# The loop over the expert heads written out on all five engines

**Profile.** One profiled execution on the slowest core, in us unless ns is written; L12 is line 12 of the kernel. 1 busy time (PEld: TensorE's weight loads), 2 busy tenths in 40 slices (PEclk: granted clock), 3 DMA queues, 4 the chain that ended last, 5 costly groups with the idle time before them and its releaser, 6 DMA issues.

```text
span 2172.8 us, 26301 instructions
## 1 busy us (share of the span) xinstructions
PE 1806.6 (83%) x7490; PEld 1095.8 (50%) x7490; DVE 1527.7 (70%) x3151; ACT 984.3 (45%) x2371; POOL 902.1 (42%) x646
## 2 busy tenths in 40 slices
PE   5999997488788788787889999874888888788886
PEld 5868996344244244332458699863343343343332
DVE  5895385676877876867758934846777777778765
ACT  5447443344444444444444464442444444444443
POOL 1016765134344444344410176832444444444462
PEclk9999999789999999999999999986999999999999
DMA  4334443199999999999933443514999999999997
GB/s 179 116 129 137 153 165 126 65 422 421 422 422 422 422 422 422 422 421 420 395 107 116 135 151 132 184 47 178 421 421 421 422 422 422 422 422 422 419 412 299
DMA packets 103429, 655.95 MB, mean 302 GB/s; under 512 B 11440, under 2 KB 11440, under 8 KB 35504
## 3 DMA queue, kind: packets, MB, share of 16 engines
q0 software_dynamic: 73728, 536.90, 59.5%
q1 hardware_dynamic: 29616, 117.98, 15.9%
HBM read 652.74 MB, written 2.10 MB: 301 GB/s over the span
## 4 chain that ended last, share of the span: by engine, by line
PE 19%; DVE 11%; DMA 11%; issue 3%; ACT 2%; DVEq 2%; POOL 2%; ACTq 0%; POOLq 0%
DMA arena<-in_table,idx 11%; PE psum L545 8%; PE psum L404 3%; DVE psum L1313 2%; PE psum L405 2%; PE psum L406 2%; POOL arena L352 1%; PE psum L403 1%; DVE arena L1504 1%; ACT gates L1064 1%; DVE xn L1117 1%; PE psum L416 1%; DVE arena L1471 0%; ACT small L1061 0%; PE psum L719 0%
## 5 line engine op out<-in xcount | busy, mean ns | idle before, releaser
L545 PE MATMUL psum<-arena,gates 128*128 128x512 f32 x2048 | 1004.1, 637 | 264.6 <-ACT gates L1064 263.9
L352 POOL DMA_INDIRECT arena<-in_table,idx x512 | 600.3, 1173 | 815.2 <-PE psum L545 602.9
L1313 DVE CUSTOM_DVE_ANT_0 psum<-arena,xn 128x1024 f32<-128x1024 f32 x512 | 631.7, 1234 | 290.1 <-DMA arena<-in_table,idx 258.0
L545 PEld LDWEIGHTS psum<-arena,gates 128*128 128x128 f32 x2048 | 387.3, 200 | 848.6 <-ACT gates L1064 485.4
L371 POOL TENSOR_TENSOR w_lo<-ring,w_hi 128x1024 fp32r<-128x1024 f32 x112 | 290.9, 2613 | 352.7 <-ACT w_hi L881 352.2
L1059 ACT ACTIVATE small<-small 128x1 f32<-128x1 f32 x512 | 102.7, 201 | 558.8 <-DVE small L1313 558.3
L404 PE MATMUL psum<-h_hi,w_hi 128*128 128x256 f32 x800 | 240.4, 300 | 3.0 <-DVE h_lo L1163 2.9
L405 PE MATMUL psum<-h_lo,w_hi 128*128 128x256 f32 x800 | 226.7, 283 | 0.0
L406 PE MATMUL psum<-h_hi,w_lo 128*128 128x256 f32 x800 | 226.6, 283 | 0.0
L1064 ACT ACTIVATE gates<-const,small 128x128 f32<-128x128 f32 x512 | 205.6, 402 | 36.4 <-issue 0.9
L881 ACT ACTIVATE w_hi<-ring 128x1024 fp32r<-128x1024 f32 x112 | 118.0, 1065 | 115.8 <-PE psum L406 93.1
(11 more groups left out here) (299 smaller groups left out, 2123.3 us busy)
## 6 DMA issues: line engine op xcount, KB each, us to landing
ring<-in_units SPq DMA_DIRECT2D x176, 512.0 KB, 3.5
zs<-in_wq SPq DMA_DIRECT2D x16, 1024.0 KB, 8.9
arena<-in_table,idx POOLq DMA_INDIRECT x512, 12.8
par<-in_par SPq DMA_DIRECT2D x2, 799.0 KB, 6.4
arena<-in_mem SPq DMA_DIRECT2D x1, 1024.0 KB, 6.5
x<-in_x SPq DMA_DIRECT2D x1, 1024.0 KB, 8.6
memT_scratch<-arena SPq DMA_DIRECT2D x1, 1024.0 KB, 5.0
uT<-in_g_ffn SPq DMA_DIRECT2D x2, 512.0 KB, 6.0
```

Of the source, the lines that this page charges most:

```text
L352: pool.indirect_dma_start(out=rows[:, k % SLOTS, :], out_offset=None, in_=table_d, in_offset=bass.IndirectOffsetOnAxis(ap=idx[:, tt, k:k + ...
L545: m = nc.tensor.matmul(M[2 * tt + half][:, :], diag[:, k % 4, :], rows[:, k % SLOTS, D + half * HALF:D + (half + 1) * HALF], start=(first ...
L1313: V.tensor_tensor_reduce(out=junk, in0=rows[:, s, 0:D], in1=xn[:, tt, :], scale=1.0, scalar=0.0, op0=ALU.mult, op1=ALU.add, accum_out=act_ ...
```

**Starting point.**

- median of 3 runs: 2178.55 us (2168.74 to 2180.14)
- the profiled execution: 2174.57 us, span 2172.8 us
- instructions: 26301
- TensorE busy: 1806.6 us (83%)
- VectorE busy: 1527.7 us (70%)
- ScalarE busy: 984.3 us (45%)
- GpSimd busy: 902.1 us (42%)
- DMA: 655.95 MB, mean 302 GB/s
- instruction packets: q8: 45 with 0.74 MB; q14: 40 with 0.33 MB

**Task.**

```python
def peer_ffn(h, wq, k1, k2, u, v):          # 8 heads, top 16 of 128 x 128 experts
    q = (xb @ wq).reshape(t, 8, 2, 128)
    s1 = einsum('thd,kd->thk', q[:, :, 0], k1); s2 = einsum('thd,kd->thk', q[:, :, 1], k2)
    v1, i1 = top_k(s1, 16); v2, i2 = top_k(s2, 16)
    cand = v1[..., :, None] + v2[..., None, :]
    top, pos = top_k(cand, 16)               # eidx: the 16 experts of each token and head
    g = softmax(top)
    ue = take(u, eidx); ve = take(v, eidx)   # 1024 floats each
    act = gelu(einsum('thkd,td->thk', ue, xb))
    return einsum('thk,thkd->td', g * act, ve)
```

**Change tried.** The hardware loop over the middle heads becomes a Python loop on each engine, so that the body stands once for each head in the program, and every wait and every address is a constant.

```diff
@@ sync
-                with sp.Fori(1, PH) as h:
+                for h in range(1, PH):
                     sp.wait_ge(wq_lo.sem, wq_lo.at(L, h))
                     sp.dma_start(wq, wq_d[L * PH + h].rearrange("p (k c) -> p k c", k=TT)).then_inc(
                         wq_in.sem, 16)
@@ gpsimd
                 gathers(L, 0, True)
-                with pool.Fori(1, PH) as h:
+                for h in range(1, PH):
                     gathers(L, h, False)
@@ tensor
                 peer_mix(L, 0, first=True)
-                with pe.Fori(1, PH - 1) as h:
+                for h in range(1, PH - 1):
                     peer_mix(L, h)
@@ scalar
-                with act.Fori(0, PH - 2) as h:
+                for h in range(PH - 2):
                     peer_of(h, True)
                 peer_of(PH - 2, False)
@@ vector
-                with dve.Fori(0, PH - 2) as h:
+                for h in range(PH - 2):
                     peer_head(L, h, True, True)
                     dve.drain()
                 peer_head(L, PH - 2, True, False)
```

**Outcome.** Change in run time: +0.87%.

With the loops written out the kernel takes 2194.76 us, the median of six runs (2190.71 to 2196.31), against 2174.97 us for six runs of the kernel before (2168.74 to 2180.14). The ratio is 1.0087, with a 95% interval of 1.0068 to 1.0106: 19.8 us slower. (The time given for the kernel before, 2178.55 us, is the median of three of these six runs.)

A forecast was written before the change was run, and what follows sets the result against it. The prediction took the gathers to bound the expert stage, the only part the change touches. It summed 2178.6 + 0 for removed work + 1 for code to load to some 2,180 us, between 2,168 and 2,193.

The forecast's parts named there:

- the gathers bound the stage: Expert stage: one gather lands every 2.49 us at 422 GB/s; the 512 need about 1,273 us whatever the engines do.
- the register work and branches are worth nothing: Expert loops: removed issue idle, 9.4 us before gathers and 22.1 us before weight loads, lies beside transfers; worth 0 us.
- The code to load: Expert stage: added instruction packets, ten times 0.09 MB, stay under 1 MB, about 2 us at 422 GB/s; 1 us summed.
- One more weak step: Trace from 2000 to 2060 us: ScalarE and VectorE mostly run the written-out seventh head, moving 421 GB/s as loops do.
- The slower end that was named: Expert stage: code loading stalls an engine, 3 us of hole in each of 10 heads, 2,209 us; slower: 0.16.

**Why the prediction was wrong.**

The time was forecast unchanged, 2,180 us between 2,168 and 2,193. The change costs 19.8 us (2194.76 against 2174.97 us, ratio 1.0087, interval 1.0068 to 1.0106). The forecast started from 2178.6 us, 3.6 us above the later median of six runs, so the time was missed by less (14.8 us) than the cost (1 us forecast).

**Main cause.** Written out, the program of each engine has to be loaded while it runs, and the packets of code take their turn among the gathers on DMA engines that have no idle time. A gather ends with 16 landing signals, and its rows are used only when all are in, so one DMA engine that is held up holds up all. In the kernel after, the last signal came 3.82 us behind the 15th in the sixth head of the first layer, against 0.42 us before. With 56 packets of idle code loaded by SyncE, which does nothing there, and all other loops kept, the kernel took 30.7 us longer (0.55 us a packet), and the last signal came 5.07 us behind. With the gathered bytes halved, so that the DMA share was 0.70 in place of 1.01, writing out all loops loaded the same 49 packets more and cost 1.6 us (2098.55 against 2096.92 us), inside the intervals.

**That the gathers bound the stage** was right. One gather of 1.05 MB lands every 2.49 us at 422 GB/s; the loss shows as 411 GB/s in 1720 to 1800 us, with DMA share 1.00 and no engine busier.

**That the register work and branches are worth nothing** was right. GpSimd's issue idle fell from 9.4 to 5.8 us in 80 us, and its wait for a free slot rose from 35.7 to 37.9 us. With TensorE's loop alone written out the time was 2176.45 us against 2177.04 us, and with the gathered bytes halved, where the gathers no longer bound, all five written-out loops brought nothing either.

**The code to load, "under 1 MB, about 2 us at 422 GB/s"**, is the step that failed. The bytes were right (0.51 MB more), but they were divided by the rate of all 16 engines, as if a packet were spread over them; the sum then took 1 us of these 2 without a reason. Each packet of code is a single transfer, and the chained start times put it on one DMA engine. There it costs more than its bytes: 8 KB take some 0.31 us, and with the stretched packet behind it the round of that engine is 0.67 to 0.97 us longer. By the writer, the cost in the time was 13.2 us for VectorE's loop alone (17 packets), 5.3 us for ScalarE's (13 packets) and none for TensorE's (14 packets of 16 KB); 5 of the 49 packets are left for the loops of GpSimd and SyncE, which were not tried alone. The sum, 17.9 us with TensorE's -0.6, is near the whole, but the table below speaks against adding: in the gather stretches VectorE's loop alone already cost as much as all five.

One more weak step: the forecast took from 2000 to 2060 us, where two engines run written-out code, that 421 GB/s are kept as in the loops, but those 60 us hold only 3 packets of code, and a delay of some 1 us on one DMA engine doesn't show in a mean over 16 engines.

The Trainium skill says under "Runtime: NRT & Kernel Launch", section "Instruction fetch mechanics", that each sequencer fetches its code ahead through a DMA queue of its own and that the cost at a block's end is mostly hidden. The trace agrees for the engine that fetches: VectorE's issue gaps did not grow. It disagrees for the kernel, by 13.2 us with VectorE's loop alone, as the fetch is hidden from its engine but not from the transfers. The same section gives refills of 16 KB; here q8's packets are 16 KB and q14's are 8 KB.

**The slower end that was named** (loading stalls an engine, 2,209 us, with a chance of 0.16 for slower) had the right trigger and the wrong victim. Nothing stalled for its own code; with VectorE's loop alone written out, VectorE's largest gaps without a wait, in front of the small instructions of line 1287, went from 2.6 to 1.7 us in 440 us, while it waited 92.0 us for rows in place of 79.4.

Both layers show where the loss sits. For the first layer the table has the time from the first gather's issue to the start of the next layer's memset, for the second the time from the first dot product to the last, and beside them how far the last landing signal of a gather came behind the 15th (median of the sixth head's 32 gathers, first and second layer):

| kernel | first layer, us | against before | second layer, us | against before | last signal behind, us |
|---|---|---|---|---|---|
| before | 1106.0 - 425.6 = 680.4 | | 2158.0 - 1508.4 = 649.6 | | 0.42, 0.72 |
| the change | 1116.9 - 427.9 = 689.0 | +8.6 | 2179.4 - 1520.8 = 658.6 | +9.0 | 3.82, 3.40 |
| VectorE's loop alone | 1112.7 - 423.5 = 689.2 | +8.8 | 2174.7 - 1515.4 = 659.3 | +9.7 | 4.50, 4.55 |
| ScalarE's loop alone | 1106.5 - 423.7 = 682.8 | +2.4 | 2163.4 - 1510.5 = 652.9 | +3.3 | 2.64, 3.31 |
| TensorE's loop alone | 1107.4 - 427.4 = 680.0 | -0.4 | 2162.4 - 1513.3 = 649.1 | -0.5 | 0.15, 0.09 |
| SyncE's long code | 1122.8 - 427.5 = 695.3 | +14.9 | 2192.1 - 1527.9 = 664.2 | +14.6 | 5.07, 4.60 |

VectorE's and ScalarE's loops alone add up to 11.2 and 13.0 us, but the change, which has both, costs 8.6 and 9.0 us there. So the costs of the single engines do not add; the largest one sets the loss, as it would if they sit on different DMA engines. These are single executions, in which the row of TensorE's loop, whose code cost nothing, differs from before by about half a microsecond. The medians of whole kernels don't settle it: 13.2 us (9.6 to 16.8) for VectorE's loop and 19.8 us (14.8 to 23.1) for the change were taken on different chips and include the parts outside the gather stretches, which vary.

The part ahead of the first gather varies by some 2 us from one execution to another, also in kernels that cost nothing (427.4 us with TensorE's loop alone), so the 2.3 us that the kernel after is later there, of the profiled execution's 21.3 us, are probably not the change's.

**What to carry to other kernels.**

Where transfers bound a stage and keep every DMA engine busy, loading code is not free: count the packets of code and price them by the DMA engine that each one occupies, not by the bytes over all 16. In such a stage keep the hardware loops, even if their register work looks wasteful; it lies in idle time. If a loop has to be written out, try each engine's alone: VectorE's cost the whole loss in the gather stretches here, TensorE's nothing. Where the DMA engines have slack (0.70 busy here), writing out cost 1.6 us, inside the intervals, and brought nothing either. A DMA share of 1.00 can hide such a loss, as it shows as longer packets; look at how far the last landing signal of a transfer comes behind the others.

**What the runs showed of the hardware.**

- A packet of code of 8 KB costs its DMA engine 0.67 or 0.97 us among gathers of 8 KB rows, one of 16 KB 1.54 us: two to three times, and one and a half times, what they take themselves (0.31 and 1.06 us). Why the gather packet behind it is stretched stays open.
- An engine with no work at all (SyncE, waiting on constants already reached) can slow a saturated kernel by 1.4%, through its code alone.
- TensorE's code comes in packets of 16 KB on q8, that of VectorE, ScalarE and SyncE in packets of 8 KB on q14, as the kernels with a single loop written out show (q8 rose only with TensorE's loop, from 45 to 59).
- The chained start times put the packets of SyncE, of VectorE and of ScalarE each on one DMA engine again and again, and TensorE's on changing ones. The growing gap in front of the last landing signal (to 5.07, 4.50 and 2.64 us, but 0.15 us for TensorE) fits this.
- Half the gathered bytes brought only 3.6% (2096.92 against 2173.90 us): VectorE's busy time in 80 us went from 60 to 64 us, and the rows then lay ready some 6.5 us ahead of it.
